# Reordering the opening of a two-layer mixer kernel: token loads and transposes ahead of the small vectors, matmuls and weight splits interleaved

**Trace summary.** The page is one execution under the profiler, slowest core; times in us unless marked ns, Lnnn a source line. Parts: engine busy times, 40 slices in busy tenths (PEclk is TensorE's granted clock), DMA queues, the critical chain, the costliest instruction groups (busy, mean ns, idle before and its releaser), DMA issues.

```text
span 1795.5 us, 21846 instructions
## 1 busy us (share of the span) xinstructions
PE 1695.3 (94%) x8301; PEld 1354.0 (75%) x8301; DVE 1156.2 (64%) x1281; ACT 914.6 (51%) x888; POOL 0.2 (0%) x4
## 2 busy tenths in 40 slices
PE   4699989899999999798988999999999999999997
PEld 2488747588888788688577888888888888888885
DVE  1686445532222332693356889798988979798986
ACT  2423532332222222535244777686767777676765
POOL 0000000000000000000000000000000000000000
PEclk9799999899999999899897999999999999999998
DMA  9423394233322222243853979798998979798993
GB/s 329 156 85 104 123 375 135 70 105 95 95 96 95 79 82 94 70 130 103 294 177 112 364 268 383 293 388 321 355 367 308 389 285 384 291 388 316 359 365 117
DMA packets 214018, 401.65 MB, mean 224 GB/s; under 512 B 8097, under 2 KB 80073, under 8 KB 213961
## 3 DMA queue, kind: packets, MB, share of 16 engines
q1 hardware_dynamic: 213960, 400.86, 62.7%
HBM read 399.78 MB, written 1.05 MB: 223 GB/s over the span
## 4 chain that ended last, share of the span: by engine, by line
PE 90%; DVE 4%; DMA 2%; ACT 2%; issue 1%; SPq 0%; DVEq 0%; ACTq 0%
PE bank L928 18%; PE bank L560 12%; PE bank L561 12%; PE bank L562 12%; PE bank L932 9%; PE bank L975 9%; PE bank L981 4%; PE bank L704 2%; PE bank L884 2%; PE bank L585 1%; PE bank L599 1%; DMA raw<-in_w_mod_dram 1%; PE bank L902 1%; PE bank L890 1%; PE bank L687 1%
## 5 line engine op out<-in xcount | busy, mean ns | idle before, releaser
L1731 DVE TENSOR_TENSOR wL<-raw,wH 128x2048 fp32r<-128x2048 f32 x264 | 598.5, 2289 | 90.1 <-ACT wH L1256 90.1
L1256 ACT ACTIVATE wH<-raw 128x2048 fp32r<-128x2048 f32 x264 | 504.5, 1918 | 153.9 <-PE bank L932 83.1
L1326 DVE TENSOR_TENSOR wL<-raw,wH 128x2048 fp32r<-128x2048 f32 (+1 forms) x67 | 151.3, 2260 | 218.9 <-ACT wH L1027 218.7
L928 PE MATMUL bank<-wH,hTeH 128*128 128x512 f32 x704 | 282.4, 401 | 2.7 <-DVE hTeL L1737 2.7
L928 PE MATMUL bank<-wH,hTeL 128*128 128x512 f32 x704 | 279.1, 396 | 0.0
L560 PE MATMUL bank<-hH,wH 128*128 128x512 f32 (+1 forms) x592 | 229.9, 388 | 20.6 <-DVE hL L1371 17.7
L561 PE MATMUL bank<-hL,wH 128*128 128x512 f32 (+1 forms) x592 | 228.8, 386 | 0.0
L562 PE MATMUL bank<-hH,wL 128*128 128x512 f32 (+1 forms) x592 | 228.5, 386 | 0.0
L1027 ACT ACTIVATE wH<-raw 128x2048 fp32r<-128x2048 f32 (+1 forms) x67 | 126.1, 1882 | 146.9 <-PE bank L562 124.8
L932 PE MATMUL bank<-wL,hTeH 128*128 128x512 f32 x704 | 193.8, 397 | 0.0
L928 PEld LDWEIGHTS bank<-wH,hTeH 128*128 128x128 f32 x704 | 133.0, 189 | 32.9 <-issue 2.9
(11 more groups left out here) (238 smaller groups left out, 2170.4 us busy)
## 6 DMA issues: line engine op xcount, KB each, us to landing
raw<-in_moe_w_gate_up_dram SPq DMA_DIRECT2D x162, 1024.0 KB
raw<-in_moe_w_down_dram SPq DMA_DIRECT2D x88, 1024.0 KB
raw<-in_w_mod_dram SPq DMA_DIRECT2D x48, 1024.0 KB
raw<-in_w_in_dram SPq DMA_DIRECT2D x22, 1024.0 KB
raw<-in_ffn_w_gate_up_dram SPq DMA_DIRECT2D x44, 512.0 KB
raw<-in_moe_w_gate_up_dram SPq DMA_DIRECT2D x32, 512.0 KB
raw<-in_ffn_w_down_dram SPq DMA_DIRECT2D x11, 1024.0 KB
raw<-in_w_out_dram SPq DMA_DIRECT2D x8, 1024.0 KB
```

The lines of the kernel that those rows point to most:

```text
L928: mm(o, hTe[m][:, k, :], w[:, i, :], start=k == 0 and m == 0, stop=False)
L1256: act_fn(wH[:, half, :], raw[:, n % RAW, :], ACT.Copy).then_inc(high_ready, 1)
L1326: V.tensor_tensor(unit_cols(wL, m % SPL, name), unit_cols(raw, at % RAW, name), f(unit_cols(wH, m % SPL, name)), ALU.subtract).then_inc(un ...
L1731: V.tensor_tensor(wL[:, half, :], raw[:, n % RAW, :], f(wH[:, half, :]), ALU.subtract).then_inc(unit_ready, 1)
```

**Timings so far.**

| | before |
|---|---|
| median of 3 runs | 1798.92 us (1796.83 to 1801.96) |
| the profiled execution | 1797.29 us |
| its span in the trace | 1795.5 us |
| PE busy / DVE busy / ACT busy | 94% / 64% / 51% |
| PE's share of the chain that ended last | 90% |
| bytes moved by DMA | 401.65 MB, mean 224 GB/s |

**Computes.**

```python
def rmsnorm(x, g):
    y = x * lax.rsqrt(jnp.mean(x * x, axis=-1, keepdims=True) + EPS) * g
def ada_modulation(cond, w_mod, b_mod):
    return jnp.split(jax.nn.silu(cond) @ w_mod + b_mod, 6, axis=-1)
def modulate(h, shift, scale):
    return h * (1 + scale) + shift
...
for layer in range(2):          # x, ctx: 256 tokens x 1024 each; w_mod 1024 x 6144; w_in 1024 x 2832
    sh1, sc1, ... = ada_modulation(c, w_mod[layer], b_mod[layer])
    csh1, csc1, ... = ada_modulation(c_ctx, w_mod[layer], b_mod[layer])
    px = modulate(rmsnorm(x, norm1_g[layer]), sh1, sc1) @ w_in[layer]
    pc = modulate(rmsnorm(xc, norm1_g[layer]), csh1, csc1) @ w_in[layer]
    ...                         # mLSTM, Fourier and convolution groups, w_out, dense or expert SwiGLU
```

**Patch.** The vectors (norm gains, condition vectors, biases, conv taps: eleven small DMAs) are issued by ScalarE's queue instead of SyncE's, and SyncE's queue goes from the first constants straight to the tokens. TensorE starts with the transposes of the tokens, and does those of the vectors after the fourth of eight. The sums of squares are done in two halves, behind the first and the second w_mod chunk. ScalarE works out the condition after its third square. The splits of the first three w_in units, which both engines did ahead of the root of the norm, now stand: g behind the root, f behind tile 0 of h, cu behind tile 5. VectorE's reciprocal thereby comes ahead of all splits. The table rows lie in the space of hH.

```diff
--- before.py
+++ after.py
@@ -46,6 +46,7 @@
 WIDE = HID // 512
 NB = WIDE + 1
 MODC = 6 * D // NCOL
+AFTER_TILE = {0: 2, 5: 3}
 
 GROUPS = [(0, 4), (4, 16), (16, 24)]
 ROWS = 4 * max(b - a for a, b in GROUPS)
@@ -180,7 +181,7 @@
 
 
         xin = u("xin", 0, [P, NTB, D])
-        rows = u("rows", 4096, [P, 3, P])
+        rows = u("rows", 0, [P, 3, P], region=h_at)
 
         sq = u("sq", 4096, [P, KT, TOK])
         rstd = u("rstd", 8192, [P, TOK])
@@ -242,6 +243,7 @@
 
 
         const_in = sem("const_in")
+        trig_in = sem("trig_in")
         rows_in = sem("rows_in")
         x_in = sem("x_in")
         small_in = sem("small_in")
@@ -502,21 +504,11 @@
         @block.sync
         def _(sp):
             sp.dma_start(const[:, 0:C_COS], const_tab[:, 0:C_COS]).then_inc(const_in, 16)
-            r0, r1, r2 = rows[:, 0, :], rows[:, 1, :], rows[:, 2, :]
-            flat = [(V_N1, norm1_g.rearrange("l (k p) -> (l k) p", p=P)), (V_N2, norm2_g.rearrange("l (k p) -> (l k) p", p=P)),
-                    (V_MG, mlstm_norm_g.rearrange("l (k p) -> (l k) p", p=P)), (V_DB, conv_db.rearrange("l (k p) -> (l k) p", p=P)),
-                    (V_CG, conv_norm_g.rearrange("l (k p) -> (l k) p", p=P)), (V_CB, conv_norm_b.rearrange("l (k p) -> (l k) p", p=P)),
-                    (V_FIN, final_norm_g.rearrange("(k p) -> k p", p=P)), (V_C, c[0].rearrange("(k p) -> k p", p=P)),
-                    (V_CC, c_ctx.rearrange("(k p) -> k p", p=P))]
-            for at, src in flat:
-                sp.dma_start(r0[at:at + src.shape[0], :], src).then_inc(rows_in, 16)
-            sp.dma_start(r1[0:96, :], b_mod.rearrange("l (k p) -> (l k) p", p=P)).then_inc(rows_in, 16)
-            sp.dma_start(r2[0:124, :], conv_dw.rearrange("l t (k p) -> (l t k) p", p=P)).then_inc(rows_in, 16)
             sp.dma_start(xin[:, 0:2, :], ctx[0].rearrange("(b p) d -> p b d", p=P)).then_inc(x_in, 16)
             sp.dma_start(xin[:, 2:4, :], x[0].rearrange("(b p) d -> p b d", p=P)).then_inc(x_in, 16)
             for n in range(RAW):
                 load(sp, n, stream[n][0], stream[n][2], stream[n][3])
-            sp.dma_start(const[:, C_COS:NCONST], const_tab[:, C_COS:NCONST]).then_inc(const_in, 16)
+            sp.dma_start(const[:, C_COS:NCONST], const_tab[:, C_COS:NCONST]).then_inc(trig_in, 16)
             with nc.allow_non_contiguous_dma(reason="a few small vectors"):
                 sp.dma_start(gbias[:, :], b_gate.rearrange("l r -> r l")).then_inc(small_in, 16)
                 sp.dma_start(wr[:, :, :], moe_w_router[0].rearrange("(k p) e -> p k e", p=P)).then_inc(small_in, 16)
@@ -653,7 +645,7 @@
 
             def fourier_channels(layer):
 
-                pe.wait_ge(const_in, 32)
+                pe.wait_ge(trig_in, 16)
                 for s in streams_of(layer):
                     if layer == 0 and s == 1:
                         pe.wait_ge(croot_ready[layer], 2)
@@ -823,10 +815,6 @@
 
 
             pe.wait_ge(const_in, 16)
-            pe.wait_ge(rows_in, 16 * 11)
-            for r, (at, n) in enumerate(((0, 76), (V_MOD, 96), (V_DW, 124))):
-                last = tp(bank[0][:, at:at + n], rows[0:n, r, :], ident[0:n, 0:n])
-            last.then_inc(vec_tp, 1)
             for n in range(KT):
                 if n == 0:
                     pe.wait_ge(x_in, 32)
@@ -835,12 +823,18 @@
                 for b in range(NTB):
                     last = tp(bank[5 + n % 2][:, b * P:(b + 1) * P], xin[:, b, n * P:(n + 1) * P], ident)
                 last.then_inc(xt_tp, 1)
-            norm_sum(0, 0, range(KT))
+                if n == 3:
+                    pe.wait_ge(rows_in, 16 * 11)
+                    for r, (at, w) in enumerate(((0, 76), (V_MOD, 96), (V_DW, 124))):
+                        last = tp(bank[0][:, at:at + w], rows[0:w, r, :], ident[0:w, 0:w])
+                    last.then_inc(vec_tp, 1)
             pe.wait_ge(condh_ready, 2)
             pe.wait_ge(pair_ready, 1)
             for g in range(*GROUPS[0]):
                 mod_half_chunk(g, 0)
                 mod_half_chunk(g, 1)
+                if g < 2:
+                    norm_sum(0, 0, range(g * KT // 2, (g + 1) * KT // 2))
             mod_transposes(0)
 
             for layer in range(LAYERS):
@@ -1012,6 +1006,16 @@
         @block.scalar
         def _(sc):
             act_fn = nc.scalar.activation
+            r0, r1, r2 = rows[:, 0, :], rows[:, 1, :], rows[:, 2, :]
+            flat = [(V_N1, norm1_g.rearrange("l (k p) -> (l k) p", p=P)), (V_N2, norm2_g.rearrange("l (k p) -> (l k) p", p=P)),
+                    (V_MG, mlstm_norm_g.rearrange("l (k p) -> (l k) p", p=P)), (V_DB, conv_db.rearrange("l (k p) -> (l k) p", p=P)),
+                    (V_CG, conv_norm_g.rearrange("l (k p) -> (l k) p", p=P)), (V_CB, conv_norm_b.rearrange("l (k p) -> (l k) p", p=P)),
+                    (V_FIN, final_norm_g.rearrange("(k p) -> k p", p=P)), (V_C, c[0].rearrange("(k p) -> k p", p=P)),
+                    (V_CC, c_ctx.rearrange("(k p) -> k p", p=P))]
+            for at, src in flat:
+                sc.dma_start(r0[at:at + src.shape[0], :], src).then_inc(rows_in, 16)
+            sc.dma_start(r1[0:96, :], b_mod.rearrange("l (k p) -> (l k) p", p=P)).then_inc(rows_in, 16)
+            sc.dma_start(r2[0:124, :], conv_dw.rearrange("l t (k p) -> (l t k) p", p=P)).then_inc(rows_in, 16)
 
             split = [0]
 
@@ -1033,7 +1037,8 @@
 
             def norm_squares(layer, i):
                 lo, hi = cols(layer, i == 0)
-                warm(ACT.Sqrt)
+                if layer or i:
+                    warm(ACT.Sqrt)
                 for k in range(KT):
                     if layer == 0 and i == 0:
                         sc.wait_ge(xt_ready, k + 1)
@@ -1042,6 +1047,9 @@
                     else:
                         sc.wait_ge(x2_ready, k + 1)
                     act_fn(sq[:, k, lo:hi], xT[:, k, lo:hi], ACT.Square).then_inc(sq_ready[layer][i], 1)
+                    if layer == 0 and i == 0 and k == 2:
+                        condition()
+                        warm(ACT.Sqrt)
                     if i == 1 and k % 2 == 0 and k:
                         high_to(place["wout", layer, k // 2] + SPL)
 
@@ -1049,6 +1057,9 @@
                 lo, hi = cols(layer, i == 0)
                 sc.wait_ge(ssq_done, 2 * layer + i + 1)
                 act_fn(rstd[:, lo:hi], sum_bank(layer, i)[:, lo:hi], ACT.Sqrt, bias=eps, scale=1.0 / D).then_inc(root_ready, 1)
+                first = layer == 0 and i == 0
+                if first:
+                    high_to(1)
                 for k in range(KT):
                     sc.wait_ge(xr_ready[layer][i], k + 1)
                     for s in streams_of(layer, i == 0):
@@ -1059,6 +1070,8 @@
                         last = act_fn(o, hpre[:, k % 2, s * 256:(s + 1) * 256], ACT.Identity,
                                       bias=mod[:, layer, 24 * i + k, s:s + 1])
                     last.then_inc(hh_ready[layer][i], 1)
+                    if first and k in AFTER_TILE:
+                        high_to(AFTER_TILE[k])
 
             def mixer(layer):
                 lo, hi = cols(layer, False)
@@ -1177,18 +1190,19 @@
                     w = V_MG + layer * MH + h
                     act_fn(y1[0][:, h, lo:hi], head_bank(h)[:, lo:hi], ACT.Copy, scale=vec[:, w:w + 1]).then_inc(yh_ready[layer], 1)
 
-            sc.wait_ge(vec_tp, 1)
-            act_fn(vec[:, :], bank[0][:, 0:NVEC], ACT.Copy).then_inc(vec_ready, 1)
-            sc.wait_ge(vec_ready, 1)
-            act_fn(cond[:, :, 0], vec[:, V_CC:V_CC + KT], ACT.Silu).then_inc(cond_ready, 1)
-            act_fn(cond[:, :, 1], vec[:, V_C:V_C + KT], ACT.Silu).then_inc(cond_ready, 1)
-            sc.wait_ge(cond_ready, 2)
-            sc.wait_ge(condh_ready, 1)
-            act_fn(condz[:, :, QUAD - 2:QUAD], cond[:, :, :], ACT.Copy).then_inc(condh_ready, 1)
+            def condition():
+
+                sc.wait_ge(vec_tp, 1)
+                act_fn(vec[:, :], bank[0][:, 0:NVEC], ACT.Copy).then_inc(vec_ready, 1)
+                sc.wait_ge(vec_ready, 1)
+                act_fn(cond[:, :, 0], vec[:, V_CC:V_CC + KT], ACT.Silu).then_inc(cond_ready, 1)
+                act_fn(cond[:, :, 1], vec[:, V_C:V_C + KT], ACT.Silu).then_inc(cond_ready, 1)
+                sc.wait_ge(cond_ready, 2)
+                sc.wait_ge(condh_ready, 1)
+                act_fn(condz[:, :, QUAD - 2:QUAD], cond[:, :, :], ACT.Copy).then_inc(condh_ready, 1)
+
             for layer in range(LAYERS):
                 norm_squares(layer, 0)
-                if layer == 0:
-                    high_to(SPL)
                 norm(layer, 0)
                 mixer(layer)
                 norm_squares(layer, 1)
@@ -1283,8 +1297,7 @@
                 sc.wait_ge(down_mm, item * DN + DN + 1)
                 sc.wait_ge(y_ready, item + 1)
                 for half in range(2):
-                    c = slice(half * NCOL, (half + 1) * NCOL)
```

(11 more changed lines are left out.)

**Predicted.** Until the first projection matmul the DMA queue, then a serial chain, was taken to bound the kernel, not PE. PE starting 11.4 us earlier, less about half a microsecond, gave 1798.9 - 11 = 1788 us, range 1783 to 1794.

**Effect.** The kernel now needs 0.59% less time.

With the change the kernel takes 1788.83 us (median of 5, 1786.53 to 1789.90) against 1800.42 us before on the same chip (median of 5). The ratio is 0.9941, 95% interval 0.9930 to 0.9952: 10.6 us faster, between 8.6 and 12.6 (the two medians by themselves lie 11.6 us apart). The two profiled executions have spans of 1795.5 us and 1786.0 us, 9.5 us apart.

What follows compares the result with a forecast made beforehand.

Steps and rivals of the forecast that it cites:

- the DMA order: Opening loads: tokens issued right behind the constants land near 9.3 us, and everything behind them some 3.5 us earlier.
- The chain behind g: From g at 36.4 us, splits, modulation copy and tile 0 let PE project near 48.3 us, 11.4 us earlier.
- the queue then stays full: DMA queue behind the early tokens: no gaps, so w_mod's last half lands near 34.6 us, g near 36.4 us.
- hiding the reciprocal: VectorE ahead of g: sums end near 27 us, so the 3.35 us reciprocal is hidden.
- only swaps places: PE's opening: vector transposes and mod chunks merely change order on PE; no gain or cost put down.
- The half microsecond given back: Early tiles: no faster on PE, and cu's low part (2.29 us) behind tile 5 costs VectorE time; about 0.5 us lost.
- The saving should pass through to the end: Behind the projection: PE carries 90% of the chain, so the 11 us saving reaches the end, 1788 us.
- The rival: Opening: vectors on their own queue land near 30 us, w_mod chunks 9 us later, about 1807 us; chance of slower 0.03.

**Why the prediction was right.**

**The size and its main cause.** The prediction gave 1788 us and a range of 1783 to 1794; measured were 1788.83 us and a ratio of 0.9941. The main cause of the gain is the places of the splits: VectorE and ScalarE no longer split the units g, f and cu ahead of the reciprocal and of the modulation, so the first projection matmul waits 11.87 us instead of 19.79 us from the arrival of g. With the moved splits alone, everything else as before, the kernel took 1789.51 us, ratio 0.9954 (0.9937 to 0.9970), and PE projected at 51.89 us instead of 59.72. That time lies in the range too, so the time alone would not have told whether the part on the DMA order was right.

**The chain behind g.** This is the serial work between the arrival of g, the first w_in unit, and the first projection matmul: split of g, modulation copy, tile 0 of h, split of f. Its terms were right almost to the tenth: forecast were 11.9 us (36.4 to 48.3; the terms named add up to 11.7), measured are 11.87 (36.98 to 48.85). The reciprocal was forecast to be hidden, as the sums end near 27 us; they end at 28.2 us, and it is over at 32.3 us, before g. Of the two moves in the chain, hiding the reciprocal gives 3.4 us and putting f's and cu's splits behind tiles of h 4.5 us at the start of the projection: with all three splits behind the reciprocal but ahead of tile 0, PE projected 16.41 us after the arrival of g (at 53.26 us), against 19.79 us before and 11.87 us with the whole change.

**The DMA order.** Forecast were 3.5 us from issuing the tokens first, as "the queue then stays full". The shift measures 2.95 us at g; the tokens, forecast to land near 9.3 us, release PE at 10.10 us, as from the first issue on they take 8.9 us instead of 7.6. But the reason was incomplete, and this step of the prediction failed: the queue keeps its lead only if PE also transposes tokens before vectors, which the prediction put down, at no cost or gain, as work that "only swaps places". With the issues moved alone the time did not change (1799.51 us, ratio 1.0001, interval 0.9991 to 1.0011): PE waited until 13.76 us for the vectors, the first w_mod slot was free at 29.2 us, and DMA ran at 226 GB/s between 24 and 30 us where the changed kernel has 342. That PE's order is what was missing there is read from the traces, as the DMA order with PE's order and nothing else did not run. Two other parts are worth nothing: with the sums of squares whole ahead of the w_mod chunks the kernel took 1788.11 us, with the vectors on SyncE's queue behind the tokens 1787.44 us.

**The half microsecond given back.** The size was right (10.87 us at the first projection matmul, 10.36 at the end of the first three outputs), the reason wrong. The prediction gave back half a microsecond for the low part of cu's split on VectorE and for early tiles that run no faster, but PE is busy without a gap from 48.85 us to the end of the group at 68.37. It is the clock: after the change 13 matmuls of the group run at a granted clock of 0.5 (1.2 GHz) with 0.43 us each, 10 before the change; at the full clock one takes 0.23 us. Three times 0.20 us is 0.6 us.

**"The saving should pass through to the end".** Nearly: 10.87 us at the first projection matmul, 8.9 us at the second norm, 9.5 us in the span. Between 195 and 325 us the mean granted clock is 0.99 before and 0.97 after, with PE's waits the same (5.9 and 5.8 us for VectorE's tiles Hs, 3.2 and 3.2 us for w_mod). How much of the 3 us of the DMA part arrives at the end stays open: splits alone have a ratio of 0.9954, the whole change 0.9941, and the intervals overlap. That the low clock costs such a head start is shown for the first 190 us, in one trace of each kernel: with six extra matmuls in two of PE's waits the same work ran at the full clock (a grant of 1.00 where it was 0.50) and reached the first w_mod chunk of the head stage 5.6 us earlier. In the time it is not shown: that kernel took 1784.36 us, ratio 0.9920 (0.9903 to 0.9938), an interval that overlaps the 0.9930 to 0.9952 of the changed kernel.

**The rival.** The fear was that the small vectors, issued on a queue of their own beside full-rate traffic, land only near 30 us. They delay, but less: the last lets PE on 9 us after its issue, at 14.01 us. What the fear got right is that their landing can undo the DMA gain, as it does where PE waits for them first.

**What to carry to other kernels.**

Where a serial chain leads to the first large matmuls, look on each in-order engine for work that stands ahead of the chain's next step and is needed only later: three splits of 1.2 to 2.3 us on VectorE ahead of a reciprocal and a copy cost 8 us here, with no instruction saved by moving them. A load issued earlier pays only as far as the consumer that frees the ring's slots also starts earlier; see whether the DMA rate dips later on before counting it. And follow a head start beyond its first event: a few microseconds can be lost within the next waits of PE if the clock falls there.

**What the runs showed of the hardware.**

TensorE's clock moved the traces of almost equal kernels by more than the DMA part of the change is worth: 4.1 us from the first projection matmul to the heads, between the whole change and the splits alone, against 2.95 us at g. The wait of about 1.65 us ahead of the gates' matmuls was followed by some 7 us at the 1.2 GHz level in the kernels before and after, with the DMA order alone and with the sums whole (after the change, the fourth output's first 14 matmuls at 0.43 us instead of 0.23: 2.8 us), by about 3.4 us with the vectors on SyncE's queue, and by none with the splits alone or with the splits ahead of tile 0. These are readings of one trace each; whether the clock falls there in every execution of a kernel was not looked at. The Trainium skill, "TensorE: Matmul & The Clock Gate", section "HAM oscillation — how this bites in real kernels", tells that a gap in PE's work lets the clock fall, so that the next burst starts slow; where the clock fell, the traces agree as to the effect (0.43 us a matmul at 0.5, 0.23 at 1.00), but the same wait was not followed by a fall in every kernel. In the head stage, 16 windows of 8 us from its first w_mod chunk on, the clock was below 0.95 in one window before, two after, four with the splits alone. Which of the waits it falls in differed from kernel to kernel, and what decides it stays open.

Small transfers beside large ones: eleven vectors of 0.15 MB in all, issued on a second queue from 0.74 to 5.1 us, were complete near 13.8 us, while 2 MB of tokens issued at 1.20 and 1.67 us were complete at 10.1 us. In the kernel before, with the vectors ahead of the tokens on one queue, the last of them was issued at 4.87 us and let PE start at 7.43 us.
